# Tokens laid out by channel in the opening of an eight-core layer kernel, and a new order in its last stage

## The chip, the cores and the metric

The kernel runs on the eight cores of one Trainium2 chip. No core talks to another: each gets all weights and the whole sequence, and computes 128 rows of the output. Times are microseconds (us) on the device, of the slowest core. Engines are called PE (TensorE, matmuls), PEld (its weight loads), DVE (VectorE), ACT (ScalarE), POOL (GpSimd) and SP (SyncE, which issues most transfers).

## The reference, cut to what matters

Two layers follow each other over 1024 tokens and 16 meta tokens, 1024 channels each. The opening of the kernel is the first norm of the first layer and its projections to latents and index keys; the last stage is the second layer from its own norm to the output.

```python
def rms_norm(x, g):
    xf = x.astype(jnp.float32)
    y = xf * lax.rsqrt(jnp.mean(xf * xf, axis=-1, keepdims=True) + EPS)
    return (y * g.astype(jnp.float32)).astype(x.dtype)

def hybrid_layer(h, norm1_g, w_in, ...):
    xn = rms_norm(h, norm1_g)
    p = xn @ w_in
    (u_pool, q, c_lat, q_idx, k_idx, w_idx, cb, cc, cu, g_raw) = split_columns(p)
    ...
    h = h + m @ w_o
    hn = rms_norm(h, norm2_g)
    gate, up = jnp.split(hn @ w_gate_up, 2, axis=-1)
    return h + (jax.nn.silu(gate) * up) @ w_down

# first_block ends in rms_norm(h, final_g); second_block then does
        h = rms_norm_2(x, pre_norm_g[layer])
        proj = h @ w_in[layer]
        a_u, a_v, sq, sk, sv, mq, z = jnp.split(proj, split_at, axis=-1)
        ...
        y = jnp.concatenate([y_a, y_b, y_c], axis=-1) * jax.nn.silu(z)
        x = x + rms_norm_2(y @ w_out[layer], post_norm_g[layer])
```

## The kernel before

**Numbers in two halves.** Every operand of a matmul is kept as a rounded high part and a low part (value minus high part), and each product is three matmuls (`three`, L605 to L609): high by high, low by high, high by low. Weights come in 178 panels of 128 x 1024 numbers (512 KB). For each panel SP issues the load, ACT writes the high part (`high`, L1052), and POOL (L2111, four pieces of 256 columns) or DVE (L1456, one piece) writes the low part. The set `LATE_LOW_DVE` says which panels of the last stage are DVE's; the others are POOL's. Panels are worked on strictly in their order on each engine; the calls `prepare(...)` place them between the other work of ACT and DVE. The order of everything on each engine is the order in which the code is written, with semaphores between the engines.

**The opening** (0 to 61 us). The tokens stand in four groups (`GROUPS`): group 0 is the core's own 256 tokens with 16 ahead of them (272), groups 1 to 3 the other 768. They are loaded as rows, one token on each partition (`x_rows`). ACT and DVE square and sum a row tile (`squares`), DVE adds eps and takes the reciprocal (`factors`), ACT the root (`root`), DVE scales the rows (`scaled`, L1507). PE turns each 128 x 128 block (`turned`, L671), because a matmul wants the channels on the partitions. ACT reads the turned block from PSUM, times the gain, as the high part (`turned_high`, L1111); DVE writes the low part, also from PSUM (`turned_low`, L1514). PE then runs `keys_of("c", g)` (latents) and `keys_of("ki", g)` (index keys): eight steps k of three matmuls, step k waiting for the low part of chunk k. The turns of the next group stand between these steps. The own tokens are turned a second time unscaled (`own_turned`, L657) and kept as `xt` for the residual. Behind `ki` of group 2 stand two query projections (`qi`, panels 3 and 4), then `c` and `ki` of group 3, then the sums of the latents' squares (L707).

**The last stage** (569 us to the end). PE runs memory values, then `sk`, `sm`, `sv`, `av`, `au`, `z` and `wout`. `wout` has two halves of the output and eight panels, in the order 0, 1, 4, 5, 2, 3, 6, 7. ACT has written the residual rows as `x2_tok`; POOL multiplies them by `final_g` behind panel ("z", 6) (L2121), and DVE's last instructions (L2084) add them to the scaled result.

Of the kernel before, what the change touches and what calls it, by code (L numbers as in the profile page):

```python
# [80 lines left out]
GROUP_ROWS = [(6, 7, 8), (0, 1), (2, 3), (4, 5)]  # L81
ROW_AT = [(P * r, P) for r in range(6)] + [(REST0 - HALO, HALO), (REST0, P), (REST0 + P, P)]

ROWS_ACT = [7, 6, 1, 3, 5]
ROWS_DVE = [8, 0, 2, 4]
# [87 lines left out]
LATE_LOW_DVE = {("sm", 1), ("sm", 3), ("sv", 0), ("av", 1), ("av", 2), ("av", 3), ("z", 0), ("z", 1), ("z", 3), ("z", 4), ("wout", 0), ("wout", 1), ("wout", 3), ("wout", 6), ("wout", 7)}  # L173
# [50 lines left out]
def build(nc, I, out, rb_scratch):  # L224
    with ExitStack() as ctx:
# [54 lines left out]
        XT = region(KD * OWN * 4)  # L280
# [17 lines left out]
        own_rows = place("own_rows", [P, 2, D], F32, XH)  # L298
        xt = place("xt", [P, KD, OWN], F32, XT)
        x_rows = place("x_rows", [P, 9, D], F32, XROWS)  # L300
# [122 lines left out]
        x_load = [sem(f"x_load{r}") for r in range(9)]  # L423
# [9 lines left out]
        raw_full, raw_read, row_sq, row_sq_dve, row_inv, row_rt, row_scaled = sem("raw_full"), sem("raw_read"), sem("row_sq"), sem("row_sq_dve"), sem("row_inv"), sem("row_rt"), sem("row_scaled")  # L433
        heads_done, keys_copied = sem("heads_done"), sem("keys_copied")
        row_ms, xt_full, xhi_done, xlo_done = sem("row_ms"), sem("xt_full"), sem("xhi_done"), sem("xlo_done")
# [94 lines left out]
        with nc.Block() as block:  # L530
            @block.sync
            def _(sp):
# [9 lines left out]
                def load_row(r):  # L542
                    t0, n = ROW_AT[r]
                    sp.dma_start(x_rows[0:n, r, :], I["x_rot"][t0:t0 + n, :]).then_inc(x_load[r], 16)

                load_row(7)
                load(0)
                load_row(0)
                load(1)
                load_row(2)  # L550
                load_row(4)
# [29 lines left out]
            def _(pe):  # L581
# [61 lines left out]
                def turn_left(n):  # L643
                    if n < KD:
                        pe.wait_ge(xlo_done, n + 1)
                    elif n < 2 * KD:
                        pe.wait_ge(raw_read, n - KD + 1)
                    else:
                        pe.wait_ge(xlo_done, n - KD + 1)

                def own_turned(c):
                    if c == 0:
                        for r in (7, 8):
                            pe.wait_ge(x_load[r], 16)
                    turn_left(KD + c - 4)
                    for i in range(2):
                        mm = pe.transpose(ps[:, 4 + c % 4, P * i:P * i + P], x_rows[:, 7 + i, P * c:P * c + P], ident[:, :])  # L657
                    mm.then_inc(raw_full, 1)

                def turned(g, c):  # L660

                    if c == 0:
                        pe.wait_ge(row_scaled, sum(len(r) for r in GROUP_ROWS[:g + 1]))
                    n = KD * g + c + (KD if g else 0)
                    if n >= 4:
                        turn_left(n - 4)
                    o = 0
                    for r in GROUP_ROWS[g]:
                        k = ROW_AT[r][1]
                        row = own_rows[:, r - 7, :] if r >= 7 else x_rows[0:k, r, :]  # L670
                        mm = pe.transpose(ps[:, 4 + c % 4, o:o + k], row[:, P * c:P * c + P], ident[0:k, 0:k])  # L671
                        o += k
                    mm.then_inc(xt_full, 1)

                def keys_of(kind, g, beside=None):

                    n = GROUPS[g][1]
                    p = ("c", "ki").index(kind)
# [11 lines left out]
                for c in range(KD):  # L690
                    turned(0, c)
# [1541 lines left out]
```

## Time and profile before

| | us |
|---|---|
| time, median of 3 runs (lowest, highest) | 649.49 (648.0, 651.63) |
| the profiled execution | 647.44 |
| its span, slowest core | 645.3 |
| spans of the eight cores | 639.2 to 645.3 |
| PE busy | 606.2 |
| first matmul starts | 13.26 |
| opening ends (first sum of squared latents on PE) | 61.26 |

The span is what the trace shows of the slowest core; the profiled execution took 2.1 us more, and the median of the unprofiled runs is another 2.1 us above that. A row of a timeline gives start, duration, engine, line, operation and tiles, with the idle time ahead of it and what ended that in brackets. Where PE works without a gap, its own work sets the time; where it has a gap, the row names who was late.

### The profile page before, as it was taken

What the parts mean: (1) busy time and instruction counts of PE and PEld (TensorE: products, weight loads), DVE (VectorE), ACT (ScalarE), POOL (GpSimd) and SP (SyncE); (2) the same over time, 40 slices, a digit from 0 to 9 for tenths busy, and PEclk for the clock granted to TensorE, in tenths of its full rate; (3) what the DMA queues carried; (4) which work ended last, traced back from release to release, by engine and by line L of the source; (5) the groups of instructions that cost most, each with busy time, mean ns of one, the idle gap of its engine ahead of it and who ended that gap; (6) DMA issues with size and microseconds to landing.
All of it is one profiled execution on the core that took longest, in us unless ns stands there. A gap on an engine that the chain in (4) does not pass through costs nothing.

```text
span 645.3 us, 12158 instructions; the slowest of 8 cores (639.2 to 645.3 us)
## 1 busy us (share of the span) xinstructions
PE 606.2 (94%) x4632; PEld 570.5 (88%) x4632; DVE 455.1 (71%) x828; ACT 388.3 (60%) x644; POOL 428.4 (66%) x521
## 2 busy tenths in 40 slices
PE   1989999999999999999999999999999999999994
PEld 1889889899998988888999999999999999988773
DVE  2872799999987999886377764765765344369874
ACT  3773776677798546566475653544544544568871
POOL 2445799989999976413694663753764555669891
PEclk9989899999999999999999999999999999999998
DMA  8714134445456441205245459656954555647820
GB/s 244 265 67 132 66 122 131 141 136 189 166 184 216 133 153 41 92 0 163 69 163 172 155 164 289 225 164 155 361 193 151 155 180 181 216 172 245 269 78 33
DMA packets 29009, 103.69 MB, mean 161 GB/s; under 512 B 3332, under 2 KB 3976, under 8 KB 28824
## 3 DMA queue, kind: packets, MB, share of 16 engines
q1 hardware_dynamic: 28056, 99.72, 48.0%
q10 hardware_dynamic: 896, 3.21, 1.6%
q8 instruction: 37, 0.61, 0.4%
q14 instruction: 20, 0.16, 0.1%
HBM read 102.38 MB, written 0.53 MB: 159 GB/s over the span
## 4 chain that ended last, share of the span: by engine, by line
PE 38%; DVE 11%; POOL 6%; ACT 6%; DMA 4%; issue 3%; SPq 1%; POOLq 0%; DVEq 0%; ACTq 0%
PE ps L609 36%; POOL ring_lo L2111 4%; DMA raw<-in_panels 3%; ACT ring_hi L1052 2%; DVE logit L1790 2%; POOL more_lo L2111 2%; DMA raw_more<-in_panels 1%; PE ps L801 1%; DVE pt_lo L1812 1%; ACT tested L1244 1%; DVE logit L1807 1%; DVE prior L1761 1%; ACT p L1368 0%; ACT more_hi L1052 0%; DVE score L1767 0%
## 5 line engine op out<-in xcount | busy, mean ns | idle before, releaser
L2111 POOL TENSOR_TENSOR ring_lo<-raw,ring_hi 128x256 fp32r<-128x256 f32 (+1 forms) x376 | 317.3, 878 | 136.3 <-ACT ring_hi L1052 136.2
L1052 ACT CAST ring_hi<-raw 128x1024 fp32r<-128x1024 f32 (+1 forms) x127 | 131.3, 1039 | 43.5 <-PE ps L609 32.6
L609 PE MATMUL ps<-xo_hi,ring_hi 128*128 128x256 f32 (+1 forms) x344 | 99.7, 290 | 3.7 <-POOL ring_lo L2111 2.4
L609 PE MATMUL ps<-hn_hi,ring_hi 128*128 128x256 f32 x352 | 100.5, 286 | 0.6 <-POOL ring_lo L2111 0.3
L609 PE MATMUL ps<-hn_lo,ring_hi 128*128 128x256 f32 x352 | 99.6, 283 | 0.0
L609 PE MATMUL ps<-hn_hi,ring_lo 128*128 128x256 f32 x352 | 99.6, 283 | 0.0
L609 PE MATMUL ps<-xo_lo,ring_hi 128*128 128x256 f32 (+1 forms) x344 | 97.5, 284 | 0.0
L609 PE MATMUL ps<-xo_hi,ring_lo 128*128 128x256 f32 (+1 forms) x344 | 97.3, 283 | 0.0
L609 PEld LDWEIGHTS ps<-xo_hi,ring_hi 128*128 128x128 f32 x344 | 65.3, 190 | 8.6 <-issue 4.8
L609 PEld LDWEIGHTS ps<-hn_hi,ring_hi 128*128 128x128 f32 x352 | 67.5, 192 | 2.2 <-issue 0.8
L2111 POOL TENSOR_TENSOR ring_lo<-raw_more,ring_hi 128x256 fp32r<-128x256 f32 (+1 forms) x60 | 48.2, 835 | 31.8 <-ACT ring_hi L1052 31.8
L609 PEld LDWEIGHTS ps<-hn_lo,ring_hi 128*128 128x128 f32 x352 | 67.5, 192 | 0.2 <-issue 0.2
L609 PEld LDWEIGHTS ps<-hn_hi,ring_lo 128*128 128x128 f32 x352 | 67.5, 192 | 0.0
L609 PEld LDWEIGHTS ps<-xo_lo,ring_hi 128*128 128x128 f32 x344 | 65.3, 190 | 0.2
L609 PEld LDWEIGHTS ps<-xo_hi,ring_lo 128*128 128x128 f32 x344 | 65.4, 190 | 0.0
L1456 DVE TENSOR_TENSOR ring_lo<-raw,ring_hi 128x1024 fp32r<-128x1024 f32 (+1 forms) x33 | 44.4, 1348 | 16.6 <-ACT ring_hi L1052 16.5
L609 PE MATMUL ps<-a_hi,ring_hi 128*128 128x256 f32 x176 | 49.8, 283 | 0.0
L609 PE MATMUL ps<-a_lo,ring_hi 128*128 128x256 f32 x176 | 49.8, 283 | 0.0
L609 PE MATMUL ps<-a_hi,ring_lo 128*128 128x256 f32 x176 | 49.8, 283 | 0.0
L1052 ACT CAST ring_hi<-raw_more 128x1024 fp32r<-128x1024 f32 (+1 forms) x33 | 33.4, 1021 | 20.4 <-PE ps L609 14.7
L1244 ACT ACTIVATE tested<-signed_s,cand 128x1040 f32<-128x1040 f32 x31 | 36.1, 1165 | 11.9 <-DVE cand L1718 11.3
L1582 DVE SCALAR_TENSOR_TENSOR score<-relu_s,w_tok,score 128x456 f32<-128x456 f32 (+2 forms) x40 | 34.9, 872 | 5.7 <-ACT relu_s L1173 2.3
(430 smaller groups left out, 1699.6 us busy)
## 6 DMA issues: line engine op xcount, KB each, us to landing
raw<-in_panels SPq DMA_DIRECT2D x137, 512.0 KB, 3.9
raw_more<-in_panels SPq DMA_DIRECT2D x33, 512.0 KB, 4.9
x_rows<-in_x_rot ACTq DMA_DIRECT2D x4, 512.0 KB, 13.1
x_rows<-in_x_rot SPq DMA_DIRECT2D x4, 512.0 KB, 13.8
rows<-in_rows SPq DMA_DIRECT2D x1, 1538.0 KB, 10.5
raw_more<-in_panels SPq DMA_DIRECT2D x4, 384.0 KB, 4.1
raw<-in_panels SPq DMA_DIRECT2D x4, 384.0 KB, 4.1
mem_rows<-in_mem SPq DMA_DIRECT2D x2, 512.0 KB, 6.2
```

What stands on the lines that cost most here:

```text
L609: mm = pe.matmul(out_, a[x], b[y], start=first and i == 0, stop=last and i == 2)
L801: mm = pe.transpose(ps[0:k, n % 2, P * h:P * h + P], logit[:, g % 2, h, P * r:P * r + k], ident[:, :])
L1052: act.copy(w_parts(p)[0], raw_of(p)).then_inc(whi_done, 1)
L1244: act.activation(part(tested, 1), part(signed_s, 1), ACT.Sign, bias=of(cand, 1), accum_out=of(count, 1)).then_inc(lead_done, 1)
L1456: dve.tensor_tensor(lo, raw_of(p), hi, ALU.subtract).then_inc(wlo_dve, 1)
L1582: dve.scalar_tensor_tensor(out=score[:, a:a + w], in0=relu_s[:, r, 0:w], scalar=w_tok[:, blk, h:h + 1], in1=score[:, a:a + w], op0=ALU.mul ...
L1761: dve.tensor_tensor_scan(prior, equal, equal, 0.0, ALU.add, ALU.max).then_inc(done, 1)
L1790: o = dve.tensor_tensor_reduce(logit[:, g % 2, h, 0:main], flat(logits_bank(n), main), score[:, SC_AT[b]:SC_AT[b] + main], 1.0, SENT, ALU. ...
L1807: dve.tensor_scalar(logit[:, g % 2, h, 0:nk], logit[:, g % 2, h, 0:nk], inv_sum[:, g % 2, h:h + 1], None, ALU.mult).then_inc(prob_done, 1)
L1812: dve.tensor_tensor(pt_lo[0:k, n % 3, :], ps[0:k, n % 2, :], pt_hi[0:k, n % 3, :], ALU.subtract).then_inc(ptlo_done, 1)
L2111: o = pool.tensor_tensor(lo[:, wide * j:wide * j + wide], src[:, wide * j:wide * j + wide], hi[:, wide * j:wide * j + wide], ALU.subtract)
```

## The change

**Opening.** The host lays the tokens out by channel: `in_x_own` (own tokens) and `in_x_rest` (three other groups), channel on the partition. They are loaded in halves of four chunks: own chunks 0 to 3 and the rest's first halves by SP, the second halves by ACT's queue. No turn is left. The own tokens land where `xt` lives, so no second copy is made.

For each group the squares are computed on whole tiles (own: ACT one half, DVE the other; rest: ACT one half, POOL the other, behind the low parts of panels 1, 2 and 3). DVE adds the halves in two steps (`summed`). PE adds over the partitions with products against a column of ones (`sums`). DVE and ACT make the factor per token (`factors`, `root`), and PE spreads it over all partitions (`spread`). The own tokens are scaled before the matmuls by DVE (`own_scaled`, a float32 tile `xn_f`), then split into high (ACT) and low (DVE, `own_low`). The others are split unscaled, times the gain, straight from SBUF (`rest_high`, `rest_low`); their factor is applied to the results of the matmuls: ACT copies the spread factor to SBUF, DVE multiplies the latents and index keys by it when it reads them from PSUM, and ACT squares and rounds the products.

**Last stage.** On PE `av` and `au` are split differently about the logits and turns. `LATE_LOW_DVE` has 17 panels instead of 15, with other members, and the `prepare` calls of ACT and DVE move with them. POOL's residual rows (`x2_tok`) come behind panel ("wout", 7), POOL's last, instead of ("z", 6).

```diff
-    def keys_of(kind, g, beside=None): ...
+    def sums(g):
+        pe.wait_ge(sq_summed, 2 * g + 2)
+        ...
+                mm = pe.matmul(ps[0:k, SUM_BANK[g], a + j:a + j + 1], of_chunks[:, i, P * j:P * j + k], ones[:, 0:1], start=i == 0, stop=i == 1)
+        mm.then_inc(sums_full, 1)
...
-                keys_of("c", 0, own_turned)
-                keys_of("ki", 0, lambda c: turned(1, c))
-                keys_of("c", 1, lambda c: turned(2, c))
-                keys_of("ki", 1)
-                keys_of("c", 2, lambda c: turned(3, c))
-                keys_of("ki", 2)
-                for m in range(2):
-                    columns(("qi", m), xo, HALO, OWN)
+                sums(0)
+                spread(0)
+                for k in range(KD + 3):
+                    if k < KD:
+                        keys_step("c", 0, k)
+                    if k >= 3:
+                        keys_step("ki", 0, k - 3)
+                keys_of("c", 1)
+                for k in range(KD):
+                    keys_step("ki", 1, k)
+                    if k == 0:
+                        sums(1)
+                keys_of("c", 2)
+                spread(1)
+                for k in range(KD):
+                    keys_step("ki", 2, k)
+                    if k == 3:
+                        sums(2)
+                columns(("qi", 0), xo, HALO, OWN)
+                spread(2)
+                sums(3)
+                columns(("qi", 1), xo, HALO, OWN)
                 keys_of("c", 3)
+                spread(3)
                 keys_of("ki", 3)
...
+                def rest_low(g):
+                    for c in range(KD):
+                        dve.wait_ge(xhi_done, KD * g + c + 1)
+                        hi, lo = x_group(g)
+                        dve.scalar_tensor_tensor(out=lo[:, c, :], in0=x_in[g][:, c, :], scalar=v("norm1_g", c), in1=hi[:, c, :],
+                                                 op0=ALU.mult, op1=ALU.subtract).then_inc(xlo_done, 1)
...
-                    if PANELS[p] == ("z", 6):
+                    if PANELS[p] == ("wout", 7):
                         pool.wait_ge(x2_copied, 2)
```

What stands in a row on DVE in the opening, before: from the second scaling of rows to the low part of group 3 (`xg_lo_102` serves groups 1 and 3, `xg_lo_103` group 2).

```order
18 L1507 TENSOR_SCALAR x_rows<-x_rows,rstd 128x1024 [waits row_rt]
19 L1507 TENSOR_SCALAR x_rows<-x_rows,rstd 128x1024
20 L1521 COPY c_raw<-ps 128x272 [waits act_read]
21 L1514 SCALAR_TENSOR_TENSOR xg_lo_102<-ps,vec,xg_hi_100 128x256 [waits xhi_done] x8
22 L1477 TENSOR_TENSOR ki_lo<-ps,ki_hi 128x272 [waits act_read]
23 L1514 SCALAR_TENSOR_TENSOR xg_lo_103<-ps,vec,xg_hi_101 128x256 [waits xhi_done] x8
24 L1521 COPY c_raw<-ps 128x256 [waits act_read]
```

The same stretch of DVE in the changed kernel, from the low part of group 1 to the factors of group 2.

```order
22 L1522 SCALAR_TENSOR_TENSOR xg_lo_110<-x_in_98,vec,xg_hi_108 128x256 [waits xhi_done] x8
23 L1532 COPY c_raw<-ps 128x272 [waits lin_full]
24 L1483 TENSOR_TENSOR ki_lo<-ps,ki_hi 128x272 [waits act_read]
25 L1494 TENSOR_TENSOR rest_sum<-rest_sq 128x1024 [waits sq_pool,sq_act]
26 L1496 TENSOR_TENSOR rest_sum<-rest_sum 128x512 [waits sq_summed]
27 L1506 TENSOR_SCALAR ss<-ps 128x2 [waits sums_full]
28 L1508 RECIPROCAL rstd<-ss 128x2 [waits row_step]
29 L1522 SCALAR_TENSOR_TENSOR xg_lo_111<-x_in_99,vec,xg_hi_109 128x256 [waits xhi_done] x8
30 L1530 TENSOR_TENSOR c_raw<-ps,spread_s 128x256 [waits spread_read,lin_full]
31 L1537 TENSOR_TENSOR ki_f<-ps,spread_s 128x256 [waits lin_full]
32 L1483 TENSOR_TENSOR ki_lo<-ki_f,ki_hi 128x256 [waits act_read]
33 L1494 TENSOR_TENSOR rest_sum<-rest_sq 128x1024 [waits sums_full,sq_pool,sq_act]
```

Between two low parts of a group now stand the whole chain of sums and factors and the scaled reads; the rows before had only a copy or a subtraction there.

On PE in the changed kernel, the first steps of `ki` of group 1, with the sums behind step 0.

```order
79 L615 MATMUL ps<-xg_hi_108,res_hi 128x256 [waits xlo_done,wlo_pool]
80 L615 MATMUL ps<-xg_lo_110,res_hi 128x256
81 L615 MATMUL ps<-xg_hi_108,res_lo 128x256
82 L656 MATMUL ps<-ones,rest_sum 128x1 [waits sq_summed]
83 L656 MATMUL ps<-ones,rest_sum 128x1 x3
84 L615 MATMUL ps<-xg_hi_108,res_hi 128x256 [waits xlo_done]
```

Before, nothing but matmuls stood at this place; now the remaining 21 matmuls of `ki` and all of `c` of group 2 are queued behind a wait for DVE's sums.

On POOL, the tail of the program before (`x_tok` is `x2_tok`).

```order
261 L2111 TENSOR_TENSOR ring_lo<-raw,ring_hi 128x256 [waits whi_done]
262 L2111 TENSOR_TENSOR ring_lo<-raw,ring_hi 128x256 x3
263 L2121 TENSOR_TENSOR x_tok<-x_tok,rows 128x1024 [waits x2_copied]
264 L2111 TENSOR_TENSOR ring_lo<-raw_more,ring_hi 128x256 [waits whi_done]
265 L2111 TENSOR_TENSOR ring_lo<-raw_more,ring_hi 128x256 x3
266 L2111 TENSOR_TENSOR more_lo<-raw_more,more_hi 128x256 [waits whi_done]
267 L2111 TENSOR_TENSOR more_lo<-raw_more,more_hi 128x256 x3
268 L2111 TENSOR_TENSOR more_lo<-raw,more_hi 128x256 [waits whi_done]
269 L2111 TENSOR_TENSOR more_lo<-raw,more_hi 128x256 x3
270 L2111 TENSOR_TENSOR ring_lo<-raw,ring_hi 128x256 [waits whi_done]
271 L2111 TENSOR_TENSOR ring_lo<-raw,ring_hi 128x256 x3
```

And in the changed kernel.

```order
265 L2134 TENSOR_TENSOR ring_lo<-raw,ring_hi 128x256 [waits whi_done]
266 L2134 TENSOR_TENSOR ring_lo<-raw,ring_hi 128x256 x3
267 L2134 TENSOR_TENSOR more_lo<-raw_more,more_hi 128x256 [waits whi_done]
268 L2134 TENSOR_TENSOR more_lo<-raw_more,more_hi 128x256 x3
269 L2134 TENSOR_TENSOR ring_lo<-raw,ring_hi 128x256 [waits whi_done]
270 L2134 TENSOR_TENSOR ring_lo<-raw,ring_hi 128x256 x3
271 L2134 TENSOR_TENSOR ring_lo<-raw_more,ring_hi 128x256 [waits whi_done]
272 L2134 TENSOR_TENSOR ring_lo<-raw_more,ring_hi 128x256 x3
273 L2152 TENSOR_TENSOR x_tok<-x_tok,rows 128x1024 [waits x2_copied]
```

Behind the residual rows there were four panels of low parts (`z` 7, `wout` 4, 5 and 2); now three `wout` panels (4, 2 and 7) are left to POOL, and the residual rows follow them.

## Rows read from the trace of the kernel before

**Rows 1.** Page, part 1: busy time, share of the span, instructions of each engine.

```profile
PE 606.2 (94%) x4632; PEld 570.5 (88%) x4632; DVE 455.1 (71%) x828; ACT 388.3 (60%) x644; POOL 428.4 (66%) x521
```

**Rows 2.** Windows: length, busy PE, PEld, DVE, ACT, POOL, granted clock, DMA share, GB/s.

```profile
41.90:45.30 3.40, 3.40 (x18) 3.40 (x17) 2.13 (x5) 1.81 (x5) 3.40 (x6) 0.52 0.42 154
...
66.00:555.00 489.00, 479.61 (x3799) 458.63 (x3794) 360.40 (x671) 295.40 (x478) 335.87 (x404) 1.00 0.50 159
...
632.20:635.60 3.40, 3.40 (x8) 2.65 (x9) 0.91 (x1) 0.00 (x0) 0.00 (x0) 0.51 0.00 0
635.60:645.30 9.70, 3.88 (x17) 2.86 (x15) 3.08 (x7) 1.58 (x5) 0.00 (x0) 0.85 0.14 54
```

**Rows 3.** Timeline, all engines: own tokens' first square and first turn.

```profile
7.81 1.06 ACT L1084 ACTIVATE relu_s<-x_rows 128x1024 f32<-128x1024 f32 x1 [0.58 <-DMA x_rows<-in_x_rot]
...
13.26 0.26 PE L671 MATMUL ps<-ident,x_rows 16*128 16x16 f32 x1 [13.26 <-DVE own_rows L1507]
```

**Rows 4.** Line L1071 (own rows, issued at 0.8 us).

```profile
DMA to landing us min/median/max: 7.2/7.2/7.2
```

**Rows 5.** Line L540, second panel, issued at 2.2 us.

```profile
DMA to landing us min/median/max: 14.2/14.2/14.2
```

**Rows 6.** Lines L707 and L715: duration ns min/median/max, first and last start us.

```profile
L707 PE MATMUL ps<-ones,c_sq x18: 163/250/250, 61.3 to 63.1; 128*128 128x1 f32 x16, 128*16 128x1 f32 x2
...
L715 PE MATMUL ps<-ident,c_inv x9: 224/272/323, 64.2 to 65.2; 128*128 128x128 f32 x8, 16*128 16x16 f32 x1
```

**Rows 7.** Groups by form, DVE, 31 to 65 us: count | busy us, mean ns | idle before.

```profile
L1514 DVE SCALAR_TENSOR_TENSOR xg_lo<-ps,vec,xg_hi 128x256 fp32r<-128x256 f32 x19 | 8.8, 482 | 2.5 <-ACT xg_hi L1111 1.6
...
L1477 DVE TENSOR_TENSOR ki_lo<-ps,ki_hi 128x256 fp32r<-128x256 f32 x3 | 1.3, 424 | 5.5 <-ACT ki_hi L1123 5.5
L1521 DVE COPY c_raw<-ps 128x256 f32<-128x256 f32 x3 | 1.3, 420 | 2.5 <-ACT c_sq L1116 2.5
```

**Rows 8.** The same view for ACT, 31 to 65 us.

```profile
L1111 ACT ACTIVATE xg_hi<-ps,vec 128x256 fp32r<-128x256 f32 x18 | 8.1, 475 | 2.7 <-PE ps L671 1.7
L1052 ACT CAST ring_hi<-raw 128x1024 fp32r<-128x1024 f32 x5 | 5.0, 1048 | 0.0
...
L1123 ACT CAST ki_hi<-ps 128x256 fp32r<-128x256 f32 x3 | 1.1, 369 | 4.6 <-PE ps L609 4.6
```

**Rows 9.** Lines L1514, L1932, L1848 and L1456 on DVE: ns min/median/max, starts.

```profile
L1514 DVE SCALAR_TENSOR_TENSOR xg_lo<-ps,vec,xg_hi x24: 475/484/485, 28.5 to 47.7; 128x256 fp32r<-128x256 f32 x24
...
L1932 DVE SCALAR_TENSOR_TENSOR x2n_lo<-xt,gfg,x2n_hi x8: 474/477/955, 518.3 to 567.0; 128x256 fp32r<-128x256 f32 x8
...
L1848 DVE SCALAR_TENSOR_TENSOR m_lo<-mix,m_hi x8: 411/954/960, 320.8 to 340.0; 128x256 fp32r<-128x256 f32 x8
...
L1456 DVE TENSOR_TENSOR ring_lo<-raw,ring_hi x33: 948/1224/1779, 336.9 to 629.7; 128x1024 fp32r<-128x1024 f32 x31, 128x768 fp32r<-128x768 f32 x2
```

**Rows 10.** Timeline of POOL in the opening, panels 3 and 4.

```profile
42.11 5.56 POOL L2111 TENSOR_TENSOR ring_lo<-raw,ring_hi 128x256 fp32r<-128x256 f32 x8
```

**Rows 11.** Timeline of PE: turns between two steps, and the wait ahead of group 3.

```profile
31.47 0.39 PE L671 MATMUL ps<-ident,x_rows 128*128 128x128 f32 x2
31.61 0.36 PE L609 MATMUL ps<-xg_hi,res_hi 128*128 128x256 f32 x1
...
32.06 0.38 PE L671 MATMUL ps<-ident,x_rows 128*128 128x128 f32 x2
...
41.06 0.44 PE L671 MATMUL ps<-ident,x_rows 128*128 128x128 f32 x2 [1.94 <-DVE x_rows L1507]
```

**Rows 12.** Timeline of POOL, last stage: residual rows, and the last low part.

```profile
612.82 2.83 POOL L2121 TENSOR_TENSOR x_tok<-x_tok,rows 128x1024 f32<-128x1024 f32 x1
...
627.26 4.77 POOL L2111 TENSOR_TENSOR ring_lo<-raw,ring_hi 128x256 fp32r<-128x256 f32 x4
```

**Rows 13.** Timeline of PE: the last wait of the last stage.

```profile
632.17 0.66 PE L609 MATMUL ps<-ring_hi,yt_hi 128*128 128x512 f32 x1 [2.40 <-POOL ring_lo L2111]
```

**Rows 14.** Timeline of DVE: the last low parts.

```profile
628.27 3.18 DVE L1456 TENSOR_TENSOR ring_lo<-raw,ring_hi 128x1024 fp32r<-128x1024 f32 x2
```

More of the change, by code:

```diff
@@ L80 @@
 GROUPS = [(REST0 - HALO, TO), (0, OWN), (OWN, OWN), (2 * OWN, OWN)]
[L81 to L85, printed above, removed]
+GROUP_COLS = [(0, 3), (3, 5), (5, 7), (7, 9)]
+SUM_BANK, SPREAD_BANK = (5, 6, 7, 4), (4, 5, 6, 7)
+REST_SQUARES = (1, 2, 3)
 PIECES = [(0, 352), (352, 352), (704, 336)]
@@ L660, in turned @@
[L660 to L673, printed above, removed]
@@ L677, in keys_of, with spread, keys_step @@
+                def spread(g):
+                    pe.wait_ge(row_rt, g + 1)
+                    a = GROUP_COLS[g][0]
+                    for j in range(GROUP_COLS[g][1] - a):
+                        k = min(P, GROUPS[g][1] - P * j)
+                        mm = pe.transpose(ps[:, SPREAD_BANK[g], P * j:P * j + k], rstd[0:k, a + j:a + j + 1].to_broadcast([k, P]), ident[0:k, 0:k])
+                    mm.then_inc(spread_full, 1)
+                def keys_step(kind, g, k):
                     n = GROUPS[g][1]
@@ new lines, in keys_step, with keys_of @@
+                    b = open_tile((kind, g)) if k == 0 else bank_of((kind, g))
+                    pe.wait_ge(xlo_done, KD * g + k + 1)
+                    mm = three(ps[:, b, 0:n], [a[:, P * k:P * k + P] for a in w_parts(p)], [a[:, k, 0:n] for a in x_group(g)], k == 0, k == KD - 1)
+                    if k == KD - 1:
+                        mm.then_inc(lin_full, 1)
+                def keys_of(kind, g):
+                    for k in range(KD):
+                        keys_step(kind, g, k)
@@ L1096, in _, with own_high @@
[L1096 removed]
+                act.wait_ge(own_load[0], 16)
+                act.activation(own_sq[:, 0:4, :], xt_all[:, 0:4, :], ACT.Square).then_inc(sq_act, 1)
+                prepare(0)
                 root(0)
[L1099 to L1106 removed]
+                def own_high(cs):
+                    for c in cs:
+                        act.wait_ge(xn_done, c + 1)
+                        act.copy(xo_hi[:, c, :], xn_f[:, c, :]).then_inc(xhi_done, 1)
@@ L1146, in _ @@
-                squares(5)
-                root(3)
-                prepare(4)
-                index_read(1)
-                turned_high(3)
-                latents_read(2)
-                index_read(2)
+                        act.copy(ki_hi[:, t0:t0 + n], ps[:, b, 0:n]).then_inc(act_read, 1)
+                    else:
+                        act.wait_ge(kif_done, g)
+                        act.copy(ki_hi[:, t0:t0 + n], ki_f[:, t0:t0 + n]).then_inc(act_read, 1)
+                act.wait_ge(vec_load, 16)
@@ L2202, in panel_layout, with channels_first @@
     return out
+def channels_first(tokens, t0, n):
+    a = np.take(tokens, np.arange(t0, t0 + n) % T, axis=0)
+    return a.reshape(n, KD, P).transpose(2, 1, 0)
 def kernel(**inputs):
@@ L2221 @@
         columns["previous_chunk"] = np.full((P, 1), 0.0 if core else NEG, np.float32)
-        own = {"x_rot": np.concatenate([tokens[first:], tokens[:first]], axis=0), "penalty": penalties(core, 0.0), "unseen": penalties(core, FILL),
+        own = {"x_own": channels_first(tokens, first + REST0 - HALO, TO), "x_rest": np.stack([channels_first(tokens, first + OWN * g, OWN) for g in range(3)]), "penalty": penalties(core, 0.0), "unseen": penalties(core, FILL),
                "vec": np.concatenate([columns[name] for name in VEC], axis=1)}
```

328 lines of the change are left out of this document (165 added, 163 removed).

## The prediction, made before the changed kernel ran

> **What bounds the kernel now.** I read page part 1 first: PE is busy 94% of the span [rows 1]. The windows then show that this is no average of good and bad stretches: between 66 and 555 us PE works 479.6 of 489.0 us at the full clock of 2.4 GHz [rows 2]. That stretch starts with group 3's latents, so whatever makes the opening end later or earlier moves the end of the kernel by the same amount. PE itself is short of work at two places only, and the change touches both: the opening, with its start at 13.26 [rows 3] and a wait of 1.94 at 41.06 [rows 11], and the last stage, with a wait of 2.40 at 632.17 [rows 13]. Behind both waits the granted clock is half, 1.2 GHz: 0.52 from 41.9 to 45.3 and 0.51 from 632.2 to 635.6, where 8 matmuls took the whole 3.40 us, against 17 in 3.88 us afterwards [rows 2]. That is 8 x 0.23 = 1.8 us of work in 3.4, so such a stretch costs 1.6 to 1.7 us. A difference of 0.5% (3.25 us) is about what a measurement of this kernel can tell from no change.
>
> **Opening: turns removed.** A step of three 256-column matmuls goes from 0.59 us with turns (31.47 to 32.06) to 3 x 0.12 = 0.36 without [rows 11]. There are 32 such steps, 7.4 us of PE work. But what replaces the turns lies on DVE, so the question is who is late.
>
> **Own tokens.** The own rows landed 7.2 us behind an issue at 0.8, at 8.0 [rows 4]; the halves are 557 instead of 512 KB, so 8.0 to 8.6, and I take 8.6. ACT's square of 128x1024 took 1.06 [rows 3]; for 1088 columns and a queue, 1.3. DVE's two adds read SBUF twice. The nearest rows are the low parts of 1024 columns, 948 to 1779 ns [rows 9]: 1.3 + 0.7, to 11.9. Six one-column products at 0.22 [rows 6] make 1.3 (13.2), eps, reciprocal and root 0.8 (14.0), the spread 0.4 (14.4). Before, the first turn stood at 13.26 [rows 3], so nothing is gained so far. Then DVE has 16 instructions for eight chunks: a scaling and a low part each. By the rows of 0.42 to 0.48 for 256 columns [rows 7] a chunk is 0.95, with DVE slowed 1.4; I take 1.1, so the last chunk is ready at 23.4. The second panel (index keys) lands at 16.4 [rows 5]; ACT casts it in 1.05 [rows 8] and POOL's low part takes 2.8 alone (two panels took 5.56 [rows 10]), about 21. `ki` of group 0 trails by three steps and ends at about 25.3; before it ended at 31.1, just ahead of the steps in [rows 11]. The opening is 5.7 ahead here (4 to 7).
>
> **Group 1, first wait.** DVE's eight low parts of group 1 follow (24.1 to 27.9 at 0.48), then the copy of the latents 0.4. ACT does `ki_hi` 0.37 [rows 8] behind its square of the latents, to 29.4, DVE `ki_lo` 0.42 [rows 7], to 29.9, and only then come the adds for group 1: 1.9 if free, 2.7 if POOL is busy, 2.3 taken, to 32.2; products 0.9, to 33.1. PE is there at 28.8, with c of group 1 and one step of `ki` done, and waits **3.4 us**.
>
> **The cycle.** From one group's sums to the next everything stands in one row on DVE. Sums 1 to sums 2: factors 0.4, eight low parts 4.6 (3.8 free, 7.0 slowed), the last c step 0.4, spread 0.3, ACT's copy of it 0.4, c_raw 0.4, ki_f 0.4, ki_hi 0.4, ki_lo 0.4, adds 2.3, products 0.9: **10.9**. PE has 7 steps of `ki`, 8 of `c`, a spread and 4 steps of `ki` for it, 19 x 0.36 + 0.3 = 7.1. Sums 2 stand at 44.0. Sums 2 to sums 3: factors 0.4, root 0.2, ACT's square 1.1, first high part 0.5, lows 4.6, then c_raw, ki_f, ki_hi, ki_lo 1.6, adds 2.3, products 0.9: **11.6**, against 4.6 us of work for PE (4 steps, `qi` 0, a spread). Sums 3 end at 55.6.
>
> **Behind it.** `qi` 1 needs panel 4's low part. ACT may cast it only behind `ki_hi` of group 2 (52.0), 1.05 [rows 8], to 53.0; POOL takes 2.8 alone, 4.2 slowed (the latter from 4.77 for such a panel [rows 12]); I take 3.5, to 56.5. Then `qi` 1 2.9, `c` 3 2.9, spread 0.3, `ki` 3 2.9: 65.5. Before, `ki` 3 ended at 61.4 and the first sum over latents started at 61.3 [rows 6], the half clock counted in. That is **+4.1**. With every uncertain duration at its free value the same chain gives 60.2, with every one slowed 74.4.
>
> **The clock.** A wait of 1.94 was followed by the 3.4 us at 0.52 [rows 2, 11]. I now expect three waits of 3 us and more. Behind the first and the third the matmuls are on the path (the second ends in DVE's slack), 1.7 each: 68.9, **+7.5** for the opening. Not falling at all is the lower bound (0), a loss behind all three the upper (5).
>
> **What decides the durations.** An operation of DVE that reads PSUM never slows: L1514 took 475 to 485 ns in all 24 cases, with POOL busy through the stretch from 41.9 to 45.3 [rows 2]. Those that read SBUF twice do: 411 to 960 ns for L1848, 474 to 955 for L1932, 948 to 1779 for L1456 [rows 9]. The change turns 24 low parts of the first kind into the second. L1932 had POOL beside it only for a part and has its median at 477; L1848 has it at 954. I take 4.6 for eight, nearer to the free end, since POOL is idle in much of the opening when the panel's cast is late. The Trainium skill, page "SBUF — State Buffer", section "SBUF: two separate sides", says that DVE instructions with two SBUF inputs and GpSimd instructions that read SBUF take turns on one pair of ports, as an exclusive lock held for the whole instruction. By that rule, the doubled rows [rows 9] are what any overlap costs, and the sum would go to the slowed end wherever POOL has a panel or squares to do; by the medians alone it stays nearer to the free one.
>
> **Last stage.** Three edits. POOL's residual rows, 2.83 us at 612.82 [rows 12], leave the row of work ahead of the last panels and come behind them; POOL's last low part was late by 2.40 us for PE at 632.17 [rows 13]. `z` 7 and `wout` 5 go to DVE, which had its last two low parts at 628.27, 3.18 us for both [rows 14], with nobody waiting; `wout` 7 goes the other way. Then POOL's last low part ends at about 629.6 instead of 632.0, and the residual rows by 633, well ahead of the final adds at about 641. The wait of 2.40 and the half clock behind it (1.7) go: 4.1. Next late is DVE's chain ahead of the turned gate values, since three panels more stand there; I allow a new wait of 0.7. **-3.4**. Bounds: -1 (the wait moves to another panel, the clock falls elsewhere) and -6.9 (no new wait, and earlier waits of PE on POOL's panels shorten by up to the 2.83 as well: 4.1 + 2.8).
>
> **The sum.** +7.5 - 3.4 = +4.1. On the profiled execution's 647.4 (span 645.3) this gives 651.5; the median of the runs is 2.1 above the profiled one, 649.5, so 653.6.
>
> **Rivals.** *Faster, by free durations.* DVE's operations hardly meet POOL. The place is DVE between a group's low parts and the next sums; the price is 60.2 instead of 65.5, and no fall of the clock. It decides for faster where a cycle takes under about 9.5 us, for then PE's waits stay near the 1.94 of before. -1.2 - 3.4 = -4.6: **644.9**. For it: L1932's median [rows 9]. Against it: the length of the row is 9.7 even so. Chance 0.15. *Both parts cancel.* Durations as I have them but one fall of the clock or none, or all free with one fall: opening +2 to +4, last stage -3.4: **649.8**. Chance 0.22. *The lock.* Every low part that meets POOL doubles: lows 7.0, adds 2.7, POOL's panel 4.2. Per cycle +2.8, three times, and 0.7 for panel 4: +9, with the clock's losses partly inside the longer waits; opening +13, **659**. For it: L1848 and L1456 [rows 9]. Against it: POOL has only five panels and three squares in the opening. Chance 0.12. *It doesn't do what it says.* The large loads by channel land later than the rows did (second half behind 16.4, as the panel in [rows 5]) and own tokens start by 3 later: 656.5. Chance 0.06.
>
> **How the numbers follow.** The forecast itself, 650.8 to 657, has 0.45. The chance of faster by over 0.5% is the first rival's 0.15 and a larger last-stage gain, 0.03: 0.18. Within 0.5% (646.2 to 652.7): the second rival and the lower edge of the forecast, 0.27. Slower: 0.55. The range leaves out half of the first rival and a little over half of the lock: 645.5 to 660.
>
> **What would show it.** In the profile after: own products at about 12 to 13 and `ki` of group 0 ended by 25 to 26 (the gain); PE waits ahead of the three sums, released by DVE's adds, of about 3, 4 and 6 us; the clock near 0.5 behind them; the lows' line on DVE with a mean near 575 ns (480: first rival; 900: the lock); the c sums at 66 to 69; in the last stage no wait of PE on POOL above 1 us and no half clock at the end. It would be wrong if the waits ahead of the sums are short, or if in the last stage the wait only moves to DVE's panels.

## The result, and the profile after

The changed kernel takes 652.2 us (median of 18 runs), the kernel before 647.5 in the same rounds: ratio **1.0066 (95% interval 1.0049 to 1.0084)**, so it is slower by 4.3 us. The prediction's sum was +4.1. The sum is right by luck: on the slowest core the opening cost 1.2 us more than its term and the middle 2.1 without any term, while the last stage gained 3.5 more, and these errors nearly cancel. In some executions a pair of cores shows a granted clock near 0.945 through the whole middle and takes about 9 us longer there (cores 4 and 5 of the new last stage alone: 515.1 and 515.6 us, the other six 505.3 to 506.9).

The page, part 1, answers to [rows 1]: PE is busy for 1.7 us less. The turns are gone (7.4 us by the prediction's estimate); the products for the sums, the spreads and longer stretches at half clock take back most of that, in shares that were not separated.

```profile
PE 604.5 (93%) x4589; PEld 572.1 (88%) x4589; DVE 456.1 (70%) x834; ACT 385.9 (59%) x633; POOL 428.2 (66%) x519
```

The kernel falls into three parts: up to the first sum of squared latents on PE (the opening), from there to PE's first product with `acc_f` (the middle), and from there to the end (the last stage). The starts are read from PE's timeline on every core of the profiled execution.

| us | before | after | difference |
|---|---|---|---|
| opening, slowest core | 61.3 | 70.0 | +8.7 |
| opening, mean of eight cores | 60.3 | 68.8 | +8.5 |
| middle, slowest core | 507.7 | 509.8 | +2.1 |
| middle, mean | 506.4 | 507.3 | +0.9 |
| last stage, slowest core | 76.3 | 69.4 | -6.9 |
| last stage, mean | 76.0 | 69.4 | -6.6 |

On the slowest core that makes 645.3 + 8.7 + 2.1 - 6.9 = 649.2, its span.

**Opening.** PE's timeline of the changed kernel; in brackets the idle time ahead of a row and what ended it. These rows stand where the turns of [rows 11] stood.

```profile
12.07 2.03 PE L656 MATMUL ps<-ones,own_sum 128*128 128x1 f32 x12 [12.07 <-DVE own_sum L1496]
...
32.85 1.05 PE L656 MATMUL ps<-ones,rest_sum 128*128 128x1 f32 x8 [0.46 <-DVE rest_sum L1496]
...
39.28 0.38 PE L665 MATMUL ps<-ident,rstd 128*128 128x128 f32 x2
...
44.15 1.86 PE L656 MATMUL ps<-ones,rest_sum 128*128 128x1 f32 x8 [3.06 <-DVE rest_sum L1496]
...
52.12 0.38 PE L665 MATMUL ps<-ident,rstd 128*128 128x128 f32 x2
56.98 1.87 PE L656 MATMUL ps<-ones,rest_sum 128*128 128x1 f32 x8 [4.48 <-DVE rest_sum L1496]
...
58.92 0.58 PE L615 MATMUL ps<-xo_hi,ring_hi 128*128 128x256 f32 x1
```

The sums of groups 2 and 3 come 3.06 and 4.48 us late, and both times DVE's adds end the wait; on the other seven cores these two waits are 3.05 or 3.06 and 4.48 or 4.49. DVE's timeline shows what they stood behind.

```profile
34.22 4.55 DVE L1522 SCALAR_TENSOR_TENSOR xg_lo<-x_in,vec,xg_hi 128x256 fp32r<-128x256 f32 x8
40.17 0.42 DVE L1530 TENSOR_TENSOR c_raw<-ps,spread_s 128x256 f32<-128x256 f32 x1 [1.40 <-ACT spread_s L1120]
...
41.74 1.22 DVE L1494 TENSOR_TENSOR rest_sum<-rest_sq 128x1024 f32<-128x1024 f32 x1
43.00 1.09 DVE L1496 TENSOR_TENSOR rest_sum<-rest_sum 128x512 f32<-128x512 f32 x1
46.05 0.16 DVE L1506 TENSOR_SCALAR ss<-ps 128x2 f32<-128x2 f32 x1 [1.96 <-PE ps L656]
...
48.03 3.29 DVE L1522 SCALAR_TENSOR_TENSOR xg_lo<-x_in,vec,xg_hi 128x256 fp32r<-128x256 f32 x8 [1.62 <-ACT xg_hi L1115]
53.01 0.42 DVE L1530 TENSOR_TENSOR c_raw<-ps,spread_s 128x256 f32<-128x256 f32 x1 [1.69 <-ACT spread_s L1120]
```

Before the adds DVE also waits 1.40 us for the spread factor: PE's spread at 39.28 is queued behind all of `c` of group 2, whose last step needs the last of the low parts at 34.22. In the second cycle the same wait is 1.69 us: the spread at 52.12 is queued behind `qi` 0, part of which ran at half clock. This matters below. The windows (columns as in [rows 2]) show the clock behind the two waits, and at a third place in the middle.

```profile
44.20:50.00 5.80, 5.80 (x27) 5.80 (x28) 2.30 (x7) 3.56 (x9) 3.84 (x5) 0.50 0.33 93
57.00:63.60 6.60, 6.52 (x30) 6.44 (x31) 0.76 (x3) 3.31 (x5) 4.97 (x8) 0.50 0.27 82
462.60:466.00 3.40, 3.31 (x17) 3.31 (x18) 2.82 (x4) 1.94 (x4) 2.60 (x5) 0.58 0.98 336
```

The last of them follows a wait for POOL. The wait and the half clock behind it make about 3.5 us, which is what this core's middle is longer than that of the cores at 506.2. Cores 4 and 7 wait there too (1.70 and 1.69), with the clock still at 1.00 behind it; in the kernel before no core waits over 0.8 us at that place.

```profile
462.69 0.39 PE L615 MATMUL ps<-hn_hi,ring_hi 128*128 128x256 f32 x1 [1.78 <-POOL ring_lo L2134]
```

**Last stage.** Its stretch up to PE's last matmul, before (569.0 to 639.5) and after (579.8 to 643.5), in windows. First the kernel before, with its waits over 0.5 us ahead of the one in [rows 13].

```profile
569.00:639.50 70.50, 65.01 (x368) 53.73 (x368) 52.01 (x70) 48.26 (x75) 55.95 (x57) 0.98 0.48 164
...
599.88 0.50 PE L609 MATMUL ps<-more_hi,x2n_hi 128*128 128x512 f32 x1 [0.93 <-POOL more_lo L2111]
...
604.36 0.30 PE L609 MATMUL ps<-sv_hi,p_hi 128*128 128x64 f32 x1 [0.56 <-DVE p_lo L1964]
...
616.26 0.33 PE L609 MATMUL ps<-vn_hi,wt_hi 128*128 128x128 f32 x1 [0.74 <-DVE vn_lo L2050]
...
621.15 0.33 PE L972 MATMUL ps<-ident,y_tok 128*128 128x128 f32 x1 [0.55 <-DVE y_tok L1978]
```

And the changed kernel, with its two waits over 0.5 us and POOL's last work; they answer to [rows 12, 13].

```profile
579.80:643.50 63.70, 62.25 (x368) 52.59 (x368) 48.93 (x72) 48.32 (x75) 47.66 (x49) 1.00 0.55 182
...
607.66 0.33 PE L950 MATMUL ps<-ident,p 128*128 128x128 f32 x1 [0.55 <-ACT p L1377]
...
628.38 0.50 PE L615 MATMUL ps<-ring_hi,x2n_hi 128*128 128x512 f32 x1 [0.88 <-POOL ring_lo L2134]
...
636.74 4.79 POOL L2134 TENSOR_TENSOR ring_lo<-raw_more,ring_hi 128x256 fp32r<-128x256 f32 x4
641.49 2.40 POOL L2152 TENSOR_TENSOR x_tok<-x_tok,rows 128x1024 f32<-128x1024 f32 x1
```

The same 368 matmuls take 63.7 us instead of 70.5: PE's idle time falls from 5.5 to 1.45 us, its busy time from 65.0 to 62.25, and the granted clock is 1.00 instead of 0.98. The residual rows are done at 643.9, ahead of the final add at 645.3.

### The profile page after: what moved, and what is told of

It is laid out like the page before. It is cut to its first block, busy times and chain, and to the rows that moved or that the text cites. A ratio compares the mean times of both kernels' runs of the same rounds, so it can differ in the third digit from the quotient of the medians.

```text
span 649.2 us, 12059 instructions; the slowest of 8 cores (642.4 to 649.2 us)
## 1 busy us (share of the span) xinstructions
PE 604.5 (93%) x4589; PEld 572.1 (88%) x4589; DVE 456.1 (70%) x834; ACT 385.9 (59%) x633; POOL 428.2 (66%) x519
## 4 chain that ended last, share of the span: by engine, by line
PE 47%; DVE 11%; ACT 5%; issue 3%; DMA 2%; POOL 2%; SPq 0%; DVEq 0%; ACTq 0%
PE ps L615 44%; DVE logit L1813 2%; DMA raw_more<-in_panels 2%; ACT ring_hi L1060 1%; POOL ring_lo L2134 1%; PE ps L809 1%; DVE pt_lo L1835 1%; ACT tested L1253 1%; DVE prior L1784 1%; DVE logit L1830 1%; POOL more_lo L2134 1%; ACT p L1377 1%; DVE score L1790 0%; DVE gated L1680 0%; DVE score L1794 0%
## 5 line engine op out<-in xcount | busy, mean ns | idle before, releaser
L615 PE MATMUL ps<-xo_hi,ring_hi 128*128 128x256 f32 (+1 forms) x344 | 101.1, 294 | 3.7 <-POOL ring_lo L2134 2.4
L615 PEld LDWEIGHTS ps<-xo_hi,ring_hi 128*128 128x128 f32 x344 | 66.7, 194 | 8.7 <-issue 4.8
L2134 POOL TENSOR_TENSOR ring_lo<-raw_more,ring_hi 128x256 fp32r<-128x256 f32 (+1 forms) x60 | 49.8, 862 | 33.4 <-ACT ring_hi L1060 33.4
L615 PEld LDWEIGHTS ps<-xo_lo,ring_hi 128*128 128x128 f32 x344 | 66.7, 194 | 0.2
L1253 ACT ACTIVATE tested<-signed_s,cand 128x1040 f32<-128x1040 f32 x31 | 36.1, 1164 | 11.8 <-DVE cand L1741 11.2
```

The costliest lines, as they stand in the source:

```text
L615: mm = pe.matmul(out_, a[x], b[y], start=first and i == 0, stop=last and i == 2)
L1253: act.activation(part(tested, 1), part(signed_s, 1), ACT.Sign, bias=of(cand, 1), accum_out=of(count, 1)).then_inc(lead_done, 1)
L2134: o = pool.tensor_tensor(lo[:, wide * j:wide * j + wide], src[:, wide * j:wide * j + wide], hi[:, wide * j:wide * j + wide], ALU.subtract)
```

## The experiments

All were run on chips of the same kind beside the kernel before. The parts are compared on all cores (opening, last stage) or on the cores at the usual clock (middle), and of whole times the ratio with its interval is given. "Opening" is the mean of the eight cores in microseconds, "last stage" their median.

| kernel | ratio to before | opening | last stage |
|---|---|---|---|
| before | 1 | 60.3 | 76.2 |
| changed | 1.0066 (1.0049 to 1.0084) | 68.8 | 69.4 |
| new last stage alone, twice | 0.9915 (0.9871 to 0.9958), 0.9901 (0.9867 to 0.9935) | 60.0, 59.7 | 69.4 |
| new opening alone | 1.0237 (1.019 to 1.0284) | 69.3 | 76.1 |
| residual rows alone | 0.9935 (0.9907 to 0.9964) | 60.0 | 71.8 |
| last stage without them | 0.9933 (0.9885 to 0.998) | 60.3 | 71.8 |
| clock kept | 1.0049 (1.0005 to 1.0094) | 66.2 | 69.5 |
| squares on ACT | 1.0121 (1.0051 to 1.0192) | 68.7 | 69.4 |
| spread early | 1.0009 (0.9988 to 1.003) | 65.9 | 69.5 |
| both | 0.9979 (0.9955 to 1.0002) | 64.3 | 69.4 |
| early sums | 1.0071 (1.0031 to 1.011) | 63.1 | 69.4 |
| early sums, squares on ACT, twice | 0.9879 (0.9825 to 0.9934), 0.988 (0.9854 to 0.9906) | 56.1, 56.3 | 69.4 |

**The two halves apart.** The new last stage in the old kernel:

> The kernel before with the last stage of the change alone (order of av and au, which panels' low parts are DVE's, residual rows at POOL's end); the opening is the old one. My theory, two parts that add up: the wait of 2.40 us and the half clock behind it go, so 3.4 us less than before (2.5 to 5), ratio 0.993 to 0.996. Rival, the last stage gains only because PE reaches it late: less than 1 us, ratio 0.999 or more.

The new opening with the old last stage:

> The changed kernel with the last stage of before: the new opening alone. My theory: the opening ends near 69 to 70 instead of 61.3, so 7.5 to 9 us more than before, ratio 1.012 to 1.014. Rival, the opening's loss is only the 4 us by which the whole change is slower and the last stage does nothing: ratio 1.006 to 1.008.

The last stage alone takes 69.3 to 69.8 us on the eight cores, the same as in the changed kernel: its gain of 6.8 us doesn't depend on when PE arrives, and my 3.4 was half of it. Its ratio of 0.9915 lies below the range I gave. The opening alone costs 9.0 us in the mean of the cores (69.3). Its ratio of 1.0237 (15 us) is outside the range of either theory. It is inflated, as five of its six runs had cores near 0.945; the one run without took 659.1, against a median of 647.9 for the kernel before without them, which is still 11.2 us.

**The last stage taken apart.** In the kernel before, one line is changed:

```diff
-                    if PANELS[p] == ("z", 6):
+                    if PANELS[p] == ("wout", 2):
```

> The kernel before with one line changed: the residual rows of POOL stand behind its last low part instead of behind the panel z 6. Theory: POOL's last low part is ready 2.8 us earlier, the wait of 2.40 us and the half clock behind it go; the last stage (from the first product of the pair sums to the end) takes 72 to 73 us instead of 76.2. Rival: the wait of 2.40 has its cause in ACT's cast or DVE's panels, and the stage stays above 75.

And all of the last stage's change but this line:

> The kernel before with the last stage of the change, but POOL's residual rows left behind the panel z 6. Theory: the new split of the low parts alone relieves POOL by two panels and takes all its waits but a short one; the last stage takes 69.4 to 71 us, near the full change. Rival: the residual rows are the greater part, and the stage stays at 73 or more.

Both take 71.8 us: 4.4 less than before each, 6.8 together. So each removes the wait of 2.40 us and the half clock behind it, and this can be had only once; what the second adds is 2.4 us. The residual rows alone came out a little better than I expected (72 to 73); the rest without them missed its forecast (69.4 to 71). Without the residual rows at the end, two waits on the last weight panels are left (0.99 for DVE at 620.37 and the one below), the later one still for POOL (timeline of PE, the last stage's new order alone but for that line):

```profile
627.73 0.47 PE L609 MATMUL ps<-ring_hi,yt_hi 128*128 128x512 f32 x1 [1.15 <-POOL ring_lo L2108]
```

**The clock.** PE is given work for the time of its two waits (the matmuls' results are not read):

```diff
+                def filled(g, n):
+                    for i in range(n):
+                        k = i % KD
+                        pe.matmul(ps[:, SUM_BANK[g], 256:512], xo_hi[:, k, 0:P], xo_hi[:, k, 0:OWN], start=True, stop=True)
...
                     if k == 3:
+                        filled(2, 24)
                         sums(2)
...
                 spread(2)
+                filled(3, 36)
                 sums(3)
```

> The changed kernel with 24 matmuls of 256 columns ahead of the sums of group 2 and 36 ahead of those of group 3, into an unused part of the sums' PSUM bank; their results are not read. They take about the time that PE waits there (3.1 and 4.5 us). Theory of the clock: the granted clock stays near 1.0 behind both waits instead of 0.50 for about 6 us each, the sums of squared latents start near 64.5 instead of 70, and the time is 4 to 6 us below the changed kernel. Rival, the row of work on DVE sets the pace and the half clock lies in its shade: under 1.5 us below.

Windows of one of its cores, from the sums of group 2 to those of group 3, and behind the latter:

```profile
42.97:53.80 10.83, 9.92 (x82) 9.71 (x82) 7.54 (x15) 6.30 (x14) 5.64 (x7) 1.00 0.18 51
55.80:58.80 3.00, 3.00 (x14) 3.00 (x15) 0.42 (x1) 2.81 (x4) 2.27 (x4) 0.50 0.58 175
```

From sums to sums it takes 10.85 us (42.97 to 53.82) at the full clock, and 12.83 (44.15 to 56.98) in the changed kernel: the first half clock costs 2.0 us. Behind the second the clock still fell, but for about half as long, after two short waits (0.93 and 0.89) that I had not filled. The opening ends 2.6 us earlier, not 5.5: the direction is the clock theory's, the size is between the two, and with 10.85 us a cycle the row on DVE remains what PE waits for. The whole time doesn't settle the size: by the ratios the kernel is 1.1 us below the changed one, with overlapping intervals, while its four runs without cores near 0.945 have a median of 647.5, level with 647.9 for the kernel before.

**POOL beside DVE.** The squares of groups 2 and 3 wholly on ACT:

```diff
-REST_SQUARES = (1, 2, 3)
+REST_SQUARES = (1,)
...
-                    act.activation(rest_sq[:, 0:4, :], x_in[g][:, 0:4, :], ACT.Square).then_inc(sq_act, 1)
+                    m = 4 if g == 1 else KD
+                    if g > 1:
+                        act.wait_ge(rest_load[g][1], 16)
+                    act.activation(rest_sq[:, 0:m, :], x_in[g][:, 0:m, :], ACT.Square).then_inc(sq_act, 1)
```

> The changed kernel with the squares of groups 2 and 3 wholly on ACT; POOL does only half of group 1's. Theory of contention: the eight low parts of group 2 go from 4.55 us to 3.3 or 3.4, since POOL is idle beside them, the sums of group 2 start 1 us earlier, and the time is 0.5 to 1.5 us below the changed kernel (ratio to before 1.003 to 1.006). Rival, POOL beside DVE does not matter and ACT's longer squares delay the high parts of group 3: low parts unchanged at 4.5, time the same or 1 us longer.

DVE's low parts of group 2, and PE's wait for the sums of group 2:

```profile
32.69 3.23 DVE L1525 SCALAR_TENSOR_TENSOR xg_lo<-x_in,vec,xg_hi 128x256 fp32r<-128x256 f32 x8
```

```profile
42.57 0.37 PE L656 MATMUL ps<-ones,rest_sum 128*128 128x1 f32 x1 [3.06 <-DVE rest_sum L1499]
```

Neither theory holds whole. The low parts fall from 4.55 to 3.23 us, as contention says; the wait stays at 3.06 on all eight cores. The time did not fall as forecast: two of the four runs had cores near 0.945, and the other two took 651.2 and 653.2, the level of the changed kernel. So something beside them holds DVE: the spread in PE's queue, seen above. One line moves it, with the squares as they were and with both edits:

```diff
+                spread(1)
                 keys_of("c", 2)
-                spread(1)
```

> The changed kernel with one line moved on PE: the spread of group 1's factors stands ahead of c of group 2 instead of behind it. Squares stay on POOL and ACT. Theory (two bounds stand side by side in the cycle: DVE's low parts beside POOL, 4.55 us, and PE's queue, in which the spread waits behind 24 matmuls that need the last of these low parts): with the spread out of the way DVE goes on when the low parts end, at 38.8 instead of 40.2, and PE's wait ahead of the sums of group 2 falls from 3.06 to 1.7 us. Rival (the low parts are the only bound): the wait stays at 3.06.

> The same line moved, and the squares of groups 2 and 3 wholly on ACT. Squares on ACT alone shortened the low parts of group 2 from 4.55 to 3.23 us and left PE's wait at 3.06. Theory of two bounds: together the two edits let DVE go on at about 37, and the wait ahead of the sums of group 2 falls under 0.8 us; the half clock behind it goes too. Rival (ACT's longer squares, 2.1 us, hold the copy of the spread factors): the wait is 1.5 us or more.

The wait for the sums of group 2 in the first and in the second:

```profile
41.42 0.27 PE L656 MATMUL ps<-ones,rest_sum 128*128 128x1 f32 x1 [1.61 <-DVE rest_sum L1496]
```

```profile
39.94 0.27 PE L656 MATMUL ps<-ones,rest_sum 128*128 128x1 f32 x1 [0.32 <-DVE rest_sum L1499]
...
51.02 0.37 PE L656 MATMUL ps<-ones,rest_sum 128*128 128x1 f32 x1 [5.43 <-DVE rest_sum L1499]
```

3.06, 1.61, 0.32: as forecast (1.7, under 0.8). The spread takes away 1.45 us and the squares another 1.29, but the squares only once the spread is out of the way. The windows behind this wait, for the first kernel and for both edits:

```profile
42.60:45.80 3.20, 3.20 (x17) 3.20 (x17) 1.55 (x4) 2.89 (x7) 2.72 (x4) 0.50 0.41 124
```

```profile
39.94:49.80 9.86, 5.65 (x46) 5.41 (x46) 5.79 (x14) 7.14 (x14) 2.44 (x4) 1.00 0.18 54
```

With the spread moved alone a half clock is left behind the wait of 1.61, but a shorter one; only with both edits is it gone. These kernels are at the level of the kernel before. What is left is the wait ahead of group 3's sums, 4.48 us in the first and 5.43 in the second.

**Sums ahead.** The sums stand ahead of the low parts and of the reads of the group before. On DVE:

```diff
-                rest_low(1)
-                latents_read(0)
-                index_read(0)
                 summed(1)
+                rest_low(1)
+                latents_read(0)
                 factors(1)
                 rest_low(2)
+                index_read(0)
+                summed(2)
                 latents_read(1)
                 index_scaled(1)
                 index_read(1)
-                summed(2)
                 factors(2)
                 rest_low(3)
+                summed(3)
```

ACT's squares and PE's `sums` and `spread` move with them.

> The changed kernel with the squares and sums of each group ahead of its low parts and of the reads of the group before it (on ACT, POOL, DVE and PE); nothing else is changed and nothing left out. Theory of the row: what made PE wait was that sums stood behind low parts and reads on DVE, so the waits of 3.1 and 4.5 us and the half clock behind them go, the opening ends at 56 to 59, and the time is 9 to 13 us below the changed kernel, ratio to before 0.983 to 0.993. Rival, by contention: reads of SBUF by DVE beside POOL stretch the adds and low parts wherever they stand, the waits only move, the opening ends past 64 and the time is at most 5 us below the changed kernel.

It fell short: 63.1 us, between the 56 to 59 of the theory and the rival's 64. Its ratio of 1.0071 doesn't show this gain, since all five runs that it rests on had cores near 0.945; in the profiled execution the two cores without took 638.0 and 642.6 us. DVE's and then POOL's timeline on a core of its profiled execution show why.

```profile
32.05 3.28 DVE L1521 SCALAR_TENSOR_TENSOR xg_lo<-x_in,vec,xg_hi 128x256 fp32r<-128x256 f32 x8 [1.54 <-ACT xg_hi L1115]
...
39.71 7.40 DVE L1521 SCALAR_TENSOR_TENSOR xg_lo<-x_in,vec,xg_hi 128x256 fp32r<-128x256 f32 x8
```

```profile
38.52 3.35 POOL L2133 TENSOR_TENSOR ring_lo<-raw,ring_hi 128x256 fp32r<-128x256 f32 x4
41.83 2.40 POOL L2140 TENSOR_TENSOR rest_sq<-x_in 128x512 f32<-128x512 f32 x2
44.19 3.50 POOL L2133 TENSOR_TENSOR ring_lo<-raw,ring_hi 128x256 fp32r<-128x256 f32 x4
```

Eight equal low parts took 3.28 us with POOL idle and 7.40 with POOL at work through all of them. PE then waits 4.34 us ahead of the sums of group 3. The next kernel adds the squares on ACT, casts panels 3 and 4 earlier and puts group 3's sums behind `qi` 1; which of the three does how much was not tried:

> The kernel with early sums, and with it all squares of groups 2 and 3 on ACT instead of half of them on POOL, panels 3 and 4 cast earlier by ACT, and the sums of group 3 behind the second query projection. Theory (one row on DVE, stretched where POOL works beside it): the eight low parts of group 3, which took 7.40 us beside POOL and 3.28 without, take 3.3 to 4.5; no wait of PE over 1 us from 21 us on; the opening ends at 53 to 57, ahead of the kernel before (60.3 in the mean of the cores); undisturbed cores take 631 to 635 us against 641.8 of before, a ratio of about 0.985. Rival, the low parts of group 3 are stretched by something that also stands without POOL (ACT's high parts, the loads of panels): they still take over 6 us, and the opening ends past 60.

```profile
40.76 3.23 DVE L1524 SCALAR_TENSOR_TENSOR xg_lo<-x_in,vec,xg_hi 128x256 fp32r<-128x256 f32 x8
```

(DVE's timeline in its second run.) These low parts, of group 3, are free again, while those of group 2, with POOL beside them, still take 5.09 us from 31.11 on. On this core PE has one wait of 0.95 us left from 22 us to the end of the opening, which ends at 56 in the mean, four ahead of the kernel before. It was run again, beside the new last stage alone:

> The kernel before with the new last stage once more, beside the early sums on one chip: ratio to before 0.989 to 0.992. Theory: all its gain is in the last stage (69.4 us against 76.2), which both share, so the other kernel is ahead by what its opening ends earlier.

> Early sums, squares on ACT, together with the new last stage, once more beside the one above: ratio to before 0.983 to 0.989, 2 to 4 us ahead of the kernel with the new last stage alone, since its opening ends at 56 instead of 60. Rival: the earlier end of the opening is given back in the middle, where panels' low parts come late for it, and the two kernels are within 1 us.

0.9901 and 0.988: both are clear of the kernel before, and of the changed one. Their intervals overlap, so which of the two is faster isn't settled by the ratios; the medians, 639.2 and 641.8, are 2.6 us apart. The parts say where the lead goes: the opening is 3.4 us ahead (56.3 against 59.7), the middle 1.5 longer (508.5 against 507.0), the last stage equal. So the rival has a share in it. In the middle four of the cores wait 1.3 to 2.1 us for POOL at the place of the wait at 462.69 above (449 to 452 here).

## Why the prediction was right, and where it was not

The time came out as forecast and the direction for the reason given: a longer opening, by a chain on DVE and half clock behind its waits, against a shorter last stage. That the number fits is luck, as the terms below show.

**Own tokens: right as a time, for other reasons.** Products at 12.07 (11.9 forecast), last own chunk at 25.5 (23.4), `ki` of group 0 ended at 29.0 (25.3). What failed is the term of 5.7 us gained here: it was 2. The second panel's low part was ready only at 22.8 (about 21 forecast): ACT's cast began at 18.32, after waiting for the panel's transfer, and POOL's four pieces took 3.38 us beginning at 19.45. PE also ran at half its rate until 26.2. The last two own low parts took 2.06 us together, with POOL's squares beside them.

**First wait: 3.4 forecast, 0.46 measured.** The sums of group 1 started at 32.85, within 0.7 of the forecast (32.2); it was PE that came later than I had it. The step that failed is the one above. By my own sign, short waits ahead of the sums would have meant that the account is wrong; it was for this wait.

**The cycle: right in length.** From sums to sums I had 10.9 and 11.6 us. Measured are 11.3 (32.85 to 44.15) and 12.8, with the half clock in the second, which my chain had left to a term of its own. In the first cycle I chose 4.6 for the low parts (4.55 measured), but counted them as the bound; the runs showed a second bound of the same size beside them, the spread in PE's queue. In the second they took 3.29, and a wait of 1.69 for the spread, which I had not counted, stood in for the difference. Over all 24 low parts the median was 475 ns, near the first rival's 480 and not my 575: its durations came true, but not its short cycle.

**The clock: right in kind, wrong in place and length.** I had 3.4 us at half clock behind each of three waits and counted 1.7 for the first and the third, since the second would end in DVE's slack. The first wait was short and brought no fall. Behind the second the half clock was on the path: without it the way to the next sums is 2.0 us shorter. And it lasted about 6.8 us each time, twice what I took. Behind the third, the sums took 1.94 instead of 0.91 us (56.98 to 58.92, and 32.85 to 33.76), and the next 22 matmuls 4.65 (58.92 to 63.57) where at 0.12 each they take 2.6: an estimate from these rows gives 3.0 us. Together 5.0, where I had 3.4. Without them the opening would end at 65.0; my chain had 65.5.

**`qi` 1 and the end.** I had it wait for panel 4's low part until 56.5, with the clock 58.2; measured is 58.9. On this core it starts straight behind the sums, so they were the bound; on five other cores it does wait for POOL, 0.7 to 0.8 us. The opening ended at 70.0, forecast 68.9 (the mean over the cores 68.8).

**Last stage: the term that was mis-sized.** The wait of 2.40 and the half clock went (4.1, as forecast). The step that failed is that the other waits would stay and one of 0.7 would be added: -3.4. The kernel before had four more waits in this stage, 0.93 for POOL and 0.56, 0.74 and 0.55 for DVE, 2.8 us together, which I gave no term; in their place 0.55 and 0.88 are left. Idle time fell by 4.0 us and busy time by 2.8, more than the 1.7 of one half clock, and the sum is -6.8. That this is the figure of my outer bound is luck: the bound had 2.8 us from earlier waits on POOL, of which there was one of 0.93. Shown by the runs: each of the two edits alone gives 4.4. Why busy time fell by 1.1 beyond the half clock was not tried; fewer starts behind waits, each with a longer first matmul, would do it.

**The middle: no term at all.** I had nothing between 66 and 555. One core had a wait of 1.78 and a half clock more, and was the slowest for it. Nor was this stretch all at the full clock, as I read it from the average of 1.00: just behind the opening both kernels have 3.4 us at half clock, from 65.7 before and from 74.0 after, which cancels in the difference.

**The lock.** Eight low parts took 7.40 us beside POOL against 3.28 without: DVE's low parts from SBUF can double beside POOL in this kernel. This agrees with the rule cited from the Trainium skill, page "SBUF — State Buffer", section "SBUF: two separate sides"; that one engine is held off for whole instructions, no run here shows by itself. In the changed kernel it cost little, as POOL was idle beside the low parts of two of the three groups (3.24 and 3.29 us, the third 4.55). That rival had its mechanism right and its extent wrong.

## What to carry to other kernels

An edit that takes work off the busiest engine pays only if what replaces it isn't one chain over all the others: here 7.4 us of PE's turns went, and a row of adds, products, factors, copies and reads came, of 11 us per group. Put the head of such a chain (squares and sums, which need nothing but the data) ahead of the bulk work, and look at what then runs beside it. Split a change of two parts before judging it: this one held a gain of 6.8 us and a loss of 8.5. And when shortening one operation changes nothing, look for the second wait that ends at the same moment.

## What the runs showed of the hardware that I had not expected

The half clock came in two lengths. It lasted about 3.4 us behind waits of 1.61, 1.78, 1.94 and 2.40 us and behind the pair of 0.93 and 0.89, and about 6.8 us behind waits of 3.06, 4.34, 4.48 and 5.43, where it mostly began while PE still waited. A wait of 1.7 us could also pass without it, as on cores 4 and 7 in the middle. A window of the kernel with both edits, from inside the wait of 5.43 us on:

```profile
50.00:56.40 6.40, 5.29 (x24) 5.21 (x25) 1.72 (x4) 3.08 (x5) 4.78 (x7) 0.50 0.28 84
```

PE also runs its first matmuls in the changed kernel at half its later rate without any sign in the granted clock. Both windows are from the changed kernel, with the same matmuls of 272 columns:

```profile
22.80:26.20 3.40, 3.32 (x14) 3.33 (x15) 3.40 (x6) 2.94 (x7) 2.42 (x3) 1.00 1.04 294
26.30:29.20 2.90, 2.90 (x25) 2.90 (x24) 2.73 (x8) 1.98 (x6) 0.00 (x0) 1.00 0.78 296
```

14 matmuls in 3.40 us, then 25 in 2.90, and the granted clock reads 1.00 in both.
